# Conformer depthwise convolution as two-phase Toeplitz blocks loaded by DMA, with GpSimd out of the taps and a layer norm about a centre

## The diff under test

Each 128-channel tile becomes two blocks of 64 channels. The rows of a block's operand hold the even tokens of its 64 channels and then the odd tokens (`phases`, copied by ScalarE), so that one 128x128 matrix per delay, applied to 128 columns, covers two taps and both output phases. These matrices are laid out on the host and come by DMA, 16 loads of 10 or 12 matrices through a ring of four. TensorE now covers 19 taps of tiles 0 to 4 and 23 of tiles 5 to 7; VectorE does the other 12 or 8, and adds the matmul's result in four half-tile pieces. GpSimd has no taps and no share in splitting `conv_in`. The layer norm subtracts a centre (the mean over the first six tiles) before squaring, and corrects the variance by the square of the centre's distance from the mean; sums come spread over the rows from a matmul with a matrix of 1/D. A pad of eight columns is added, two small buffers move, and `low` of a unit comes before the taps.

```diff
-CONV_PE_LAST = 20
-CONV_PE, CONV_POOL = 12, 4
+CONV_DELAYS = [10] * 5 + [12] * 3
+CONV_WIDTH = max(CONV_DELAYS) * P
+CONV_PE = 2 * min(CONV_DELAYS) - 1
+CONV_BLOCKS = D // HALF
+CONV_RING = 4
+CONV_MOST = 6
...
-POOL_SHARE = ("w_in", "wkv_x", "conv_in")
+POOL_SHARE = ("w_in", "wkv_x")
...
+        sb("align", 8)
...
-        diag_ring = [sb(f"conv_diag{i}", CONV_PE_LAST * P, F32, conf_scope) for i in range(2)]
-        pool_tap = sb("conv_pool_tap", T, F32, conf_scope)[:, :]
-        pool_acc = [sb(f"conv_pool{i}", T, F32, conf_scope)[:, :] for i in range(2)]
+        phases = sb("conv_phases", CONV_BLOCKS * (T + U_PAD) // 2, F32, conf_scope)[:, :].rearrange("p (b t) -> p b t", b=CONV_BLOCKS)
+        toep_ring = [sb(f"conv_toep{i}", CONV_WIDTH, F32, conf_scope) for i in range(CONV_RING)]
...
+            def load_toeplitz(b):
+                if b == 0:
+                    kept(sp, "down0", 3)
+                if b >= CONV_RING:
+                    sp.wait_ge(S["conv_pe"], b - CONV_RING + 1)
+                s = b % CONV_RING
+                width = CONV_DELAYS[b // 2] * P
+                sp.dma_start(toep_ring[s][:, 0:width], dram["conv_toep"][b][:, 0:width]).then_inc(S[f"toep{s}_in"], 16)
...
+                k = n - conv_unit - RAW_SLOTS - SPLIT_SLOTS
+                if k == 0:
+                    for b in range(CONV_RING):
+                        load_toeplitz(b)
+                if CONV_RING // 2 <= k < KT:
+                    load_toeplitz(2 * k)
+                    load_toeplitz(2 * k + 1)
...
             def convolve(k):
-                bank, ring = banks[5 + k % 3], diag_ring[k % 2]
-                n_pe = pe_taps(k)
-                pe.wait_ge(S["conv_u"], k + 2 - k % 2)
+                bank = banks[5 + k % 3]
+                pe.wait_ge(S["conv_phases"], k + 1)
                 if k >= 3:
-                    pe.wait_ge(S["conv_out_of"], k - 2)
-                for i in range(n_pe):
-                    pe.wait_ge(S["conv_diag"], TAPS_BEFORE[k] + i + 1)
-                    m = mm(bank[:, 0:T], ring[:, i * P:(i + 1) * P], u[:, k, i:i + T], i == 0, i == n_pe - 1)
-                m.then_inc(S["conv_pe"], 1)
-
-            def conv_sums(p):
-                pe.wait_ge(S["conv_done"], 2 * p + 2)
-                m = ones_sums(banks[4], convt, 2 * p, p == 0, p == KT // 2 - 1)
-                if p == KT // 2 - 1:
-                    m.then_inc(S["conv_sums"], 1)
+                    pe.wait_ge(S["conv_done"], k - 2)
+                delays = CONV_DELAYS[k]
+                for half in range(2):
+                    b = 2 * k + half
+                    toep, out = toep_ring[b % CONV_RING], bank[:, half * P:(half + 1) * P]
+                    pe.wait_ge(S[f"toep{b % CONV_RING}_in"], 16 * (b // CONV_RING + 1))
+                    for d in range(delays):
+                        m = mm(out, toep[:, d * P:(d + 1) * P], phases[:, b, d:d + P], d == 0, d == delays - 1)
+                    m.then_inc(S["conv_pe"], 1)
+
+            def conv_mean(k):
+                pe.wait_ge(S["conv_done"], k + 1)
+                out = banks[4][:, 0:T] if k < CONV_MOST else banks[4][:, T:2 * T]
+                m = mm(out, const("ones_d"), convt[:, k, :], k == 0, k in (CONV_MOST - 1, KT - 1))
+                if k == CONV_MOST - 1:
+                    m.then_inc(S["conv_most"], 1)
+                if k == KT - 1:
+                    m.then_inc(S["conv_mean"], 1)
+
+            def conv_variance(k):
+                m = mm(banks[2][:, 0:T], const("ones_d"), tiles(squares)[:, k, :], k == 0, k == KT - 1)
+                if k == KT - 1:
+                    m.then_inc(S["conv_squares_summed"], 1)
 
             def conformer():
                 unit = UNIT_AT["conv_in", 0]
                 for n in range(8):
                     before = {0: {(1, KT - 4): twice_sums}, 1: {(0, 4): twice_first, (1, 0): twice_rows}}
                     pair("conv_in", n, unit + n, h, h_ready(4) if n == 0 else None, before.get(n))
-                    if n >= 5 and n % 2 == 1:
-                        conv_sums((n - 5) // 2)
+                    if n >= 3:
+                        conv_mean(n - 3)
                     if n >= 2:
                         convolve(n - 2)
                 convolve(6)
-                conv_sums(2)
+                conv_mean(5)
                 convolve(7)
-                conv_sums(3)
-                pe.wait_ge(S["conv_mean_diag"], 2)
-                spread(banks[3], 0).then_inc(S["conv_mean"], 1)
-                for p in range(KT // 2):
+                for p in range(CONV_MOST // 2):
                     pe.wait_ge(S["conv_squared"], p + 1)
-                    m = ones_sums(banks[2], tiles(squares), 2 * p, p == 0, p == KT // 2 - 1)
-                m.then_inc(S["conv_squares_summed"], 1)
-                pe.wait_ge(S["conv_root_diag"], 2)
-                spread(banks[2], T).then_inc(S["conv_root_spread"], 1)
+                    conv_variance(2 * p)
+                    conv_variance(2 * p + 1)
+                conv_mean(6)
+                pe.wait_ge(S["conv_squared"], CONV_MOST // 2 + 1)
+                conv_variance(6)
+                conv_mean(7)
+                pe.wait_ge(S["conv_squared"], CONV_MOST // 2 + 2)
+                conv_variance(7)
...
             def conv_taps(k):
-                acc = convt[:, k, :]
+                acc, first = convt[:, k, :], 2 * CONV_DELAYS[k] - 1
                 dve.wait_ge(S["conv_u"], k + 2 - k % 2)
-                for tap in range(pe_taps(k) + CONV_POOL, CONV_TAPS):
-                    w, src = vec("conv_w_dw", tap * KT + k), u[:, k, tap:tap + T]
-                    if tap == pe_taps(k) + CONV_POOL:
+                for tap in range(first, CONV_TAPS):
+                    w, src = vec("conv_w_dw", (tap - CONV_PE) * KT + k), u[:, k, tap:tap + T]
+                    if tap == first:
                         step.add(dve.tensor_scalar(acc, src, w, vec("conv_b_dw", k), ALU.mult, ALU.add))
                     else:
                         last_step()
                         step.add(dve.scalar_tensor_tensor(out=acc, in0=src, scalar=w, in1=acc, op0=ALU.mult, op1=ALU.add))
-                last_step()
-                dve.wait_ge(S["conv_pe"], k + 1)
-                dve.tensor_tensor(acc, acc, banks[5 + k % 3][:, 0:T], ALU.add).then_inc(S["conv_out_of"], 1)
-                dve.wait_ge(S["conv_out_of"], k + 1)
-                dve.wait_ge(S["conv_pool"], k + 1)
-                dve.tensor_tensor(acc, acc, pool_acc[k % 2], ALU.add).then_inc(S["conv_done"], 1)
+
+            def conv_add(k):
+                last_step()
+                dve.wait_ge(S["conv_pe"], 2 * k + 2)
+                for half in range(2):
+                    rows = slice(half * HALF, (half + 1) * HALF)
+                    for phase in range(2):
+                        src = banks[5 + k % 3][phase * HALF:(phase + 1) * HALF, half * P:(half + 1) * P]
+                        dst = convt[rows, k, phase:T:2]
+                        m = dve.tensor_tensor(dst, src, dst, ALU.add)
+                m.then_inc(S["conv_done"], 1)
...
             def conv_norm():
-                dve.wait_ge(S["conv_sums"], 1)
-                step.add(dve.tensor_scalar(col_a, banks[4][:, 0:NT], 1.0 / D, None, ALU.mult))
-                last_step()
-                diagonals(col_a, S["conv_mean_diag"])
+                last = KT - 1
+                centre, off_sq = conv_th[:, 0:T], conv_spare[:, 0:T]
+                off, mean = conv_th[:, T:2 * T], conv_spare[:, T:2 * T]
+                var, root, inverse = off_sq, squares[:, 0:T], squares[:, T:2 * T]
+                most, rest = banks[4][:, 0:T], banks[4][:, T:2 * T]
+
+                def subtract(p):
+                    dve.tensor_tensor(convt[:, two(p), :], convt[:, two(p), :],
+                                      mean.unsqueeze(1).broadcast_to([P, 2, T]), ALU.subtract).then_inc(S["conv_less_mean"], 1)
+
+                dve.wait_ge(S["conv_done"], KT)
+                dve.wait_ge(S["conv_centre"], 1)
+                dve.tensor_tensor(tiles(squares)[:, last, :], convt[:, last, :], centre, ALU.subtract).then_inc(S["conv_last_centred"], 1)
                 dve.wait_ge(S["conv_mean"], 1)
-                for k in range(KT):
-                    dve.tensor_tensor(convt[:, k, :], convt[:, k, :], banks[3][:, 0:T], ALU.subtract).then_inc(S["conv_centred"], 1)
+                step.add(dve.tensor_scalar(off, most, 1.0 - KT / CONV_MOST, None, ALU.mult))
+                last_step()
+                step.add(dve.tensor_tensor(off, off, rest, ALU.add))
+                last_step()
+                step.add(dve.tensor_tensor(mean, off, centre, ALU.add))
+                step.add(dve.tensor_tensor(off_sq, off, off, ALU.mult))
+                last_step()
+                dve.wait_ge(S["conv_centred"], CONV_MOST // 2 + 1)
+                subtract(0)
+                subtract(1)
                 dve.wait_ge(S["conv_squares_summed"], 1)
```

(186 more changed lines are left out.)

## What the kernel has to compute

```python
def conformer_conv_module(h, w_in, b_in, w_dw, b_dw, ln_g, ln_b, w_out):
    a, g = jnp.split(h @ w_in + b_in, 2, axis=-1)
    u = a * jax.nn.sigmoid(g)
    u = lax.conv_general_dilated(
        u, w_dw[:, None, :].astype(u.dtype), window_strides=(1,),
        padding=[(CONV_WIDTH - 1, 0)], dimension_numbers=('NWC', 'WIO', 'NWC'),
        feature_group_count=D_MODEL) + b_dw
    uf = u.astype(jnp.float32)
    mu = jnp.mean(uf, axis=-1, keepdims=True)
    var = jnp.mean(jnp.square(uf - mu), axis=-1, keepdims=True)
    uf = (uf - mu) * lax.rsqrt(var + LN_EPS) * ln_g.astype(jnp.float32) + ln_b.astype(jnp.float32)
    u = jax.nn.silu(uf).astype(h.dtype)
    return u @ w_out
```

## Baseline

| quantity | value |
|---|---|
| median of 3 runs | 1177.0 us (1173.73 to 1178.77) |
| the profiled execution: own time, span | 1179.83 us, 1178.0 us |
| TensorE busy, share | 1133.4 us, 96% |
| VectorE busy, share | 792.8 us, 67% |
| ScalarE busy, share | 570.8 us, 48% |
| GpSimd busy, share | 157.1 us, 13% |
| mean granted TensorE clock | 0.973 |
| chain that ended last | PE 80%, DVE 15% |

### Its profile

One profiled execution on the slowest core, in us unless ns is written; L12 is line 12 of the kernel. 1 busy time (PEld: TensorE's weight loads), 2 busy tenths in 40 slices (PEclk: granted clock), 3 DMA queues, 4 the chain that ended last, 5 costly groups with the idle time before them and its releaser, 6 DMA issues.

```text
span 1178.0 us, 21157 instructions
## 1 busy us (share of the span) xinstructions
PE 1133.4 (96%) x8998; PEld 1088.4 (92%) x8998; DVE 792.8 (67%) x1245; ACT 570.8 (48%) x994; POOL 157.1 (13%) x109
## 2 busy tenths in 40 slices
PE   7999999899999999997699999999999999999998
PEld 6889899899999999986699999999998779999998
DVE  4788556848988655999567666564757765766653
ACT  5557345535444455446455444444326655545432
POOL 3334201010000003865110000011000001000000
PEclk9999999999999998998699999998989999999999
DMA  9333334414554564222035553565422002655452
GB/s 360 139 129 120 132 143 163 160 71 169 196 209 158 172 214 172 73 72 75 33 108 211 183 200 128 196 240 213 146 103 107 2 1 108 215 187 196 130 193 84
DMA packets 27311, 174.10 MB, mean 148 GB/s; under 512 B 3024, under 2 KB 3536, under 8 KB 11088
## 3 DMA queue, kind: packets, MB, share of 16 engines
q1 hardware_dynamic: 26928, 168.55, 40.3%
q10 hardware_dynamic: 288, 4.19, 0.9%
HBM read 171.68 MB, written 1.05 MB: 147 GB/s over the span
## 4 chain that ended last, share of the span: by engine, by line
PE 80%; DVE 15%; ACT 2%; issue 1%; DMA 1%; SPq 0%; ACTq 0%; DVEq 0%
PE bank L480 79%; DVE conv L1434 5%; DVE low_ring L1087 3%; PE bank L899 1%; DMA w<-in_cmp_w 1%; DVE nsa_small L1604 1%; ACT high_ring L1894 1%; DVE mqk L1181 1%; DVE nsa_w L1630 0%; DVE u L1454 0%; ACT nsa_w L2167 0%; DVE kc L1228 0%; DVE conv L1437 0%; DVE norm_diag L1112 0%; DVE x L1422 0%
## 5 line engine op out<-in xcount | busy, mean ns | idle before, releaser
L1894 ACT ACTIVATE high_ring<-raw_ring 128x1024 fp32r<-128x1024 f32 (+2 forms) x346 | 318.8, 969 | 377.6 <-PE bank L480 373.6
L480 PE MATMUL bank<-h_hi,high_ring 128*128 128x256 f32 (+1 forms) x1584 | 448.5, 283 | 8.1 <-DVE h_lo L1107 8.1
L480 PE MATMUL bank<-h_lo,high_ring 128*128 128x256 f32 (+1 forms) x1584 | 444.4, 281 | 0.0
L480 PE MATMUL bank<-h_hi,low_ring 128*128 128x256 f32 (+1 forms) x1584 | 444.1, 280 | 0.0
L1087 DVE TENSOR_TENSOR low_ring<-raw_ring,high_ring 128x1024 fp32r<-128x1024 f32 (+3 forms) x319 | 352.6, 1144 | 118.5 <-ACT high_ring L1894 118.3
L480 PEld LDWEIGHTS bank<-h_hi,high_ring 128*128 128x128 f32 (+1 forms) x1584 | 302.3, 191 | 10.3 <-issue 7.1
L480 PEld LDWEIGHTS bank<-h_lo,high_ring 128*128 128x128 f32 (+1 forms) x1584 | 302.6, 191 | 0.5 <-issue 0.2
L480 PEld LDWEIGHTS bank<-h_hi,low_ring 128*128 128x128 f32 (+1 forms) x1584 | 302.6, 191 | 0.3
L480 PE MATMUL bank<-hidden_hi,high_ring 128*128 128x256 f32 x528 | 145.7, 276 | 0.0
L480 PE MATMUL bank<-hidden_lo,high_ring 128*128 128x256 f32 x528 | 145.7, 276 | 0.0
L480 PE MATMUL bank<-hidden_hi,low_ring 128*128 128x256 f32 x528 | 145.7, 276 | 0.0
(11 more groups left out here) (297 smaller groups left out, 1642.3 us busy)
## 6 DMA issues: line engine op xcount, KB each, us to landing
raw_ring<-in_ffn_in SPq DMA_DIRECT2D x44, 1024.0 KB, 4.8
raw_ring<-in_w_up SPq DMA_DIRECT2D x22, 1024.0 KB, 4.8
raw_ring<-in_ffn_out SPq DMA_DIRECT2D x32, 704.0 KB, 4.0
raw_ring<-in_w_in SPq DMA_DIRECT2D x11, 1024.0 KB, 8.0
raw_ring<-in_w_down SPq DMA_DIRECT2D x16, 704.0 KB, 4.1
raw_ring<-in_nsa_in SPq DMA_DIRECT2D x10, 1024.0 KB, 7.0
raw_ring<-in_wkv_x SPq DMA_DIRECT2D x8, 1024.0 KB, 4.8
raw_ring<-in_conv_in SPq DMA_DIRECT2D x8, 1024.0 KB, 4.9
```

The costliest lines, as they stand in the source:

```text
L480: return pe.matmul(out, lhs, rhs, start=start, stop=stop, skip_group_check=True)
L1894: act.activation(hi[:, ks, :], raw[:, ks, :], ACT.Copy).then_inc(S["weights_hi"], 1)
```

## On the chip

Run time went up by 0.81%.

The changed kernel takes 1188.7 us (median of 6 runs, 1184.4 to 1189.4) where the kernel before takes 1177.9 us: the ratio is 1.0081 with a 95% interval of 1.0054 to 1.0108. It is slower by 0.8%, against a forecast of 1159 us.

What follows compares the result with a forecast made beforehand. TensorE was taken to bound most of the kernel, VectorE's taps the Conformer stage. Some 12 us up to the last tile and 8 in the tail, about 20, less 2 for waits, gave 1159 us, between 1147 and 1173.

Steps and rivals of the forecast that it cites:

- Together about 20 us: Conformer stage: both engines end some 12 us earlier and the tail takes 8 less, together about 20 us gained.
- less 2 for waits in each pair: Conformer stage: 2 us taken off the gain for TensorE waiting on the channel sums in each pair.
- forecast: 12, less the 2: Up to the last tile: VectorE and TensorE both end some 12 us earlier, less 2 for TensorE's waits.
- forecast: 8: Layer norm chain behind the last tile, before conv_out: an estimated 9 us, 8 less than before.
- VectorE's taps: Conformer stage: 84 of 104 taps stay on VectorE, and about 65 us become 48.
- The price of one, 0.57 us: One VectorE multiply-add: 0.57 us, from six that took 3.44 us with GpSimd nearly idle, against 0.64.
- The passes of 128 columns: TensorE's convolution: 344 float32 passes at 0.125 us, 43 us if loads stay hidden, 10 less than before.
- The rival: TensorE's convolution: weight loading and streaming add up, 0.24 us a pass, 83 us, end near 1192; chance of slower 0.09.
- The tail: From the last tile's layer norm to conv_out: 9 us instead of 17.3, without two diagonal spreads and most sums.
- The loads of the Toeplitz matrices: Conformer stage: the DMA loads of these matrices fit in, as the stage has little DMA; no time charged.
- The waits for the channel sums: Conformer stage: TensorE waits on the channel sums in each pair, 2 us in all.

## Review

### Why the prediction was wrong

**The main cause.** The change moved the activation tiles by 1088 bytes, and with that the distance of most of them from the weight rings from 64 past a multiple of 128 bytes to a multiple of 128. The float32r matmuls of the three FFNs then came 0.120 us apart instead of 0.113, and those of the other projections with these tiles 0.119 to 0.120 instead of 0.113 to 0.118. Moving the tiles by another 64 bytes, with every instruction the same, took the changed kernel from 1188.7 to 1162.2 us, faster than the kernel before by 1.4% (ratio 0.9864, 0.9828 to 0.9901). Moving the old kernel's tiles by 64 bytes took it from 1177.1 to 1214.6 us. Shifting the weight rings by 64 bytes along with the tiles left the time where it was, 1188.1 us; shifting the rings by 64 with the tiles on a multiple of 128 gave 1162.8 us. So it is the distance between tiles and rings, and not the address of one, that counts.

**The step that failed.** The prediction summed the Conformer stage, and let the rest of the 1177 us stand: "Together about 20 us", less 2 for waits in each pair, was the whole answer. That some buffers moved and a pad was added got no term. The term it lacked is 34.7 us in the two profiles, 30 of them in the three FFNs (each 181.5 us over the 1512 matmuls of its up and down projection that were compared, instead of 171.5).

**The stage itself: right, and somewhat too small.** Forecast were 20 us less 2; the stretch with the stage became 25.3 us shorter, 18.3 of it before the last sums over channels (forecast: 12, less the 2) and 7.0 behind them (forecast: 8). With the distance alone put back to 64, the whole kernel gained 14.9 us (1177.1 to 1162.2), against 18 forecast, with the first FFN still 6.7 us slower than in the kernel before.
- VectorE's taps were forecast at 48 us; they took 43.0 (39.1 for 76 multiply-adds, 3.9 for 8 first taps). The price of one, 0.57 us, was read from six taps that were taken to run with GpSimd nearly idle, and was 0.51 with GpSimd out of the taps. Two of the six still ran beside GpSimd's last work, which ended at 564.46 us; the four behind it show a lower price, 0.485 us, in the kernel before:

```profile
L1434 DVE SCALAR_TENSOR_TENSOR conv<-u,vecs,conv x4: 485/485/486, 564.8 to 566.3; 128x256 f32<-128x256 f32 x4
```

- The passes of 128 columns were forecast at 0.125 us, 43 us in all; they took 39.6. The rival, in which loading weights and streaming columns add up to 0.24 us a pass and the end lies near 1192 us, fell: that the time came out close to its number is chance, as it came by another way. (How 1192 follows is not worked out in the prediction; the 40 us that the passes would cost more, added to 1159, give 1199.)
- The tail was forecast at 9 us instead of 17.3; it took 10.3, of which the reciprocal over 256 columns, with 1.75 us, is the longest piece.
- The loads of the Toeplitz matrices did fit: no wait of TensorE in the stage is put down to a DMA, and its one wait for an operand of the convolution, 0.6 us, is for ScalarE's copies of the phases. The waits for the channel sums, forecast at 2 us, came to 2.9.

**What the trace of before could have shown.** The pace of 0.113 us is not what all of that kernel's matmuls had: those of `conv_out`, whose activations started on a multiple of 128 bytes there, came 0.120 us apart once the granted clock was full:

```profile
599.94 0.28 PE L480 MATMUL bank<-conv_act_hi,high_ring 128*128 128x256 f32 x1
600.06 0.28 PE L480 MATMUL bank<-conv_act_lo,high_ring 128*128 128x256 f32 x1
600.18 0.28 PE L480 MATMUL bank<-conv_act_hi,low_ring 128*128 128x256 f32 x1
```

Those of `w_out` came 0.118 apart, with activations at 64. Such differences between stages with the same kind of instructions, at full granted clock, were a hint that something other than the instructions sets the pace. The Trainium skill, on its page "TensorE: Matmul & The Clock Gate" (section "Step-by-step: what each phase is for"), says that "Loading the next tile's weights doesn't steal SBUF read bandwidth from the running matmul." No run here separates the two reads, so that a load takes bandwidth is not shown; but the pace of a matmul with a load beside it is not free of where the weights lie: at a distance of 64 it was 0.113 or 0.118 us, at 0 it was 0.119 or 0.120 and at 96 it was 0.120.

**What stays open.** Why the distance counts is not shown. That the two reads of TensorE collide would fit it; whether the writes of ScalarE and VectorE into the rings take part was not tried. At a distance of 64 the pace is 0.113 us in some stretches and 0.118 in others: with the wider pad the first FFN ran at 0.118 and the other two at 0.113, and nothing here shows what decides that. The slower of these two paces lies less than 1% below the 0.119 us that some stretches have at a distance of 0; what the distance of 64 alone showed is the pace of 0.113. Wherever the FFNs came at 0.113 us the distance, by the widths of the buffers, is also 192 past a multiple of 512 bytes; at a multiple of 128 the two places 128 and 256 past a multiple of 512 were tried, both at 0.119 to 0.120. So that every distance of 64 past a multiple of 128 gives 0.113 is not shown. Other distances were not tried in the FFNs; `conv_out` without the pad, at 32, ran at 0.117.

### What to carry to other kernels

A change that resizes a buffer moves every buffer allocated behind it, and where TensorE is busy for 96% of the span a few per cent on each matmul (34.7 us here, outside the stage) outweigh a stage whose stretch was cut by 18% (25.3 us). Compare the start-to-start pace of untouched matmuls before and after a change: if it moved, look at the addresses before looking at the new code. Then try the placement with a pad of its own, for both operands, rather than align one of them to a round number.

### What the runs showed of the hardware

- The pace of float32r matmuls of 256 columns with a weight load each, at full granted clock: 0.113 or 0.118 us when the moving tile starts 64 bytes past a multiple of 128 from the weights, 0.119 to 0.120 us at 0 and 0.120 us at 96. On the whole kernel this is 26.5 us (the changed one, 1188.7 to 1162.2) and 37.5 us (the one before, 1177.1 to 1214.6).
- It is a matter of the distance between tiles and weight rings: shifting both operands by 64 bytes changed 1188.7 to 1188.1 us, shifting either of them alone gave 1162.2 and 1162.8 us. The Trainium skill's page "SBUF — State Buffer" (section "Operand start alignment") asks that an operand start at a multiple of its element size and says that its runs timed nothing; all layouts here keep that rule, and their times differ by 2 to 3%.
- A float32 pass of 128 columns with a fresh weight load each takes 0.115 us (39.6/344), about half of a pass of 256 columns in the kernel before (53.4/224 = 0.238 us, some of it at half clock), so the load does not add to the streaming.
- A tap on VectorE, a multiply-add of 128x256 float32, takes 0.485 us in the kernel before once GpSimd has ended its taps, against a mean of 0.64 us over all 96.
